# Feed-forward up and down projections in plain f32 on two 64-column tiles, 68 streamed columns in place of 100, and a ring of eleven weight slots

## The chip, the cores and the metric

The kernel runs on the 8 cores of one Trainium2 chip (two dies of four cores). Each core computes 64 of the 512 positions on its own and loads all weights itself; the cores exchange nothing. The metric is the device time in microseconds of the slowest core.

## The reference

One layer of a hybrid decoder, all in f32, causal along 512 positions of 1024 channels. Cut to what is computed:

```python
proj = x @ w_in                                   # 1024 -> 7 x 1024
lru_gate, lru_in, sc_b, sc_c, sc_h, g_lru, g_sc = split(proj)
u = causal_dwconv(lru_in, 4 taps) + b
h = rg_lru(u)                                     # gates from u, then a linear scan over positions
y_lru = (gelu(lru_gate) * h) @ w_lru_out
y_sc = (sc_b * causal_dwconv(sc_c * sc_h, 3 taps)) @ w_sc_out
merged = sigmoid(g_lru + b0) * y_lru + sigmoid(g_sc + b1) * y_sc
x = layer_norm(ALPHA * x + merged @ w_mix_out)
...                                               # cross-attention, 4 heads, 256 memory tokens
x = layer_norm(ALPHA * x + att @ w_xo)
gate = causal_dwconv(x @ w_ffn_gate, 3 taps) + b  # 1024 -> 3072
ffn = (gelu(gate) * (x @ w_ffn_up)) @ w_ffn_down  # 3072 -> 1024
x = layer_norm(ALPHA * x + ffn)
```

## The kernel before

**Work of a core.** The recurrence needs all positions up to the core's own, so its input projection and its gates run over 512 columns (`lru_input`, `lru_gates`, lines 576 and 588). Everything else is needed at the core's 64 positions and at up to 4 ahead of them (`T64`, `T66`, `T68`); these projections stream the last `WIN` = 100 positions of a window.

**Weights.** All weights are cut into 184 tiles of 128 x 1024 f32 (0.5 MB) in the order of use, and SyncE loads them in pairs (1 MB, here called w 0 to w 91, in the table `LOADS`) into a ring of `SLOTS` = 10 slots. Two more slots (`MORE`) join at position `JOIN` = 46 of the list, which is w 43, in the memory of the mixer's own buffers; that first load therefore waits until `merged` is whole (line 486). Each load waits on SyncE for `tile_done`, TensorE's count of finished tiles, to pass the two tiles that its slot held; SyncE's queue is in order, so all later loads stand behind it. Two loads of the memory tokens (1 MB each) are issued by ScalarE behind the mixer.

**Stages, in TensorE's order.** The mixer has eight channels; each is one recurrence input tile (24 matmuls of 512 columns), six tiles of the other inputs (`window_tiles`, line 565), and the two recurrence gates, which need the low part of u from VectorE. Then come the two output projections (`N_SCO`, `N_LO`; the second needs `gh`, the end of the recurrence), the mixing projection and a layer norm, the queries, the attention, and its output projection with the second norm. Two tiles behind each norm are folded: they stream 68 columns of `dev_gain` (line 647). The feed-forward part has `NSEG` = 6 segments of 4 gate, 4 up and 4 down tiles; the tiles of a segment stand in the stream as gate(s), up(s), down(s-1), and the last down tiles come last.

**Two forms of matmul.** `tile` (line 535) and `columns` (line 529) multiply in plain f32: the weight block is stationary, in two halves of 64 columns that go to two column tiles of the array, and 100 columns of activations stream. A matmul in f32 shows up as two records in the profile. The recurrence, the scores and the feed-forward up and down projections use the type f32r, on operands split into a high and a low part: in `ffn_up` (line 724) and `ffn_down` (line 748) the split activations are stationary (64 high and 64 low columns), and 512 or 256 columns of the high and then of the low part of the weights stream. The split of a weight tile is a copy on ScalarE (`split`, line 837) and a subtraction on VectorE (`split`, line 1078), into `w_hi` and `w_lo`, which hold eight tiles. The two halves of a product are added at the end by a matmul with `twice`: in `ffn_up_turn` (line 737), which also turns up around, and in `out_sum` (line 779).

**The feed-forward chain.** ScalarE reads the gate, VectorE adds the taps, ScalarE applies gelu; `hidden` (line 1270) multiplies by the turned up projection into `hf`, and `h_hi` and `hidden_rest` split it. In each segment TensorE does gate, up, half of the previous segment's down tiles, the turn, and the other half (lines 785 to 800).

## Time and profile before

| what | value |
|---|---|
| three runs | 366.34, 368.15, 365.51 us; median 366.34 us |
| profiled execution, device time | 366.62 us |
| its span on the slowest core (core 5) | 364.6 us |
| spans of the eight cores | 354.7 to 364.6 us |
| mean granted clock of the cores | 0.959 to 0.985 |

The span is the time from the first to the last instruction of a core; the device time has 2.0 us more around it. The times of single rows are from core 5. PE is TensorE's matmuls, PEld its weight loads, DVE VectorE, ACT ScalarE, SP SyncE. Matmuls overlap: the time of one record is longer than the distance to the next one, and a row that merges many records gives the time from the first's start to the last's end.

### The profile page before, as it was taken

How to read it: one execution, taken by the hardware profiler on the slowest of the kernel's cores; microseconds unless marked ns; L12 is line 12 of the kernel's file. 1: busy time of each engine (PE TensorE's matmuls, PEld its weight loads, DVE VectorE, ACT ScalarE, POOL GpSimd, SP SyncE). 2: the span in 40 equal slices, each digit the busy share in tenths (PEclk: the TensorE clock that was granted, in tenths of full speed). 3: DMA queues.
4: the chain of work that ended last, by engine and by line, in shares of the span. 5: the costliest groups of instructions: out<-in, count | busy, mean ns of one | idle time of the engine just before them, and what ended most of it. 6: DMA issues, size and time to landing. Idle time of an engine off the chain costs nothing.

```text
span 364.6 us, 10715 instructions; the slowest of 8 cores (354.7 to 364.6 us)
## 1 busy us (share of the span) xinstructions
PE 331.0 (91%) x4836; PEld 301.0 (83%) x4836; DVE 204.2 (56%) x353; ACT 178.5 (49%) x294; POOL 12.9 (4%) x43
## 2 busy tenths in 40 slices
PE   7593999999999999998897997998999999999792
PEld 7493898998989989988887987997889979899581
DVE  2632457576666766652255123107568778786945
ACT  2512837557485662810235222115387587776830
POOL 0060000000000000000020000000300000000000
PEclk9697999999999999999998998999999999999968
DMA  7999999999969577994899999779999999999401
GB/s 172 324 250 334 327 337 342 324 343 333 281 209 294 210 271 219 310 324 191 247 306 345 331 340 344 289 263 309 328 301 329 330 330 340 342 342 357 191 2 29
DMA packets 15501, 103.83 MB, mean 285 GB/s; under 512 B 1760, under 2 KB 1888, under 8 KB 3552
## 3 DMA queue, kind: packets, MB, share of 16 engines
q1 hardware_dynamic: 14704, 100.00, 82.6%
q10 hardware_dynamic: 752, 3.15, 3.2%
q8 instruction: 38, 0.62, 0.7%
q14 instruction: 7, 0.06, 0.1%
HBM read 102.88 MB, written 0.26 MB: 283 GB/s over the span
## 4 chain that ended last, share of the span: by engine, by line
PE 64%; DMA 12%; DVE 11%; ACT 5%; issue 4%; SPq 3%; ACTq 1%; DVEq 0%
PE ps L532 38%; DMA ring<-in_stream 12%; PE ps L546 6%; PE ps L547 6%; PE ps L548 6%; DVE w_lo L1061 5%; PE ps L756 3%; ACT w_hi L841 2%; SPq L497 2%; PE ps L733 1%; PE ps L744 1%; PE ps L768 1%; DVE cg L1294 1%; DVE hst L1136 1%; PE ps L623 1%
## 5 line engine op out<-in xcount | busy, mean ns | idle before, releaser
L532 PE MATMUL ps<-act,ring 128*64 128x100 f32 x1856 | 85.7, 250 | 7.7 <-issue 6.5
L532 PEld LDWEIGHTS ps<-act,ring 128*64 128x64 f32 x1856 | 81.1, 137 | 11.5 <-issue 10.1
L532 PEld LDWEIGHTS ps<-xw,ring 128*64 128x64 f32 x1536 | 67.4, 139 | 9.1 <-DMA ring<-in_stream 6.2
L532 PE MATMUL ps<-xw,ring 128*64 128x100 f32 x1536 | 69.5, 252 | 5.8 <-DMA ring<-in_stream 4.7
L1061 DVE TENSOR_TENSOR w_lo<-ring,w_hi 128x1024 fp32r<-128x1024 f32 x42 | 48.9, 1220 | 21.6 <-ACT w_hi L841 21.6
L841 ACT ACTIVATE w_hi<-ring 128x1024 fp32r<-128x1024 f32 x42 | 41.2, 1046 | 3.7 <-DMA ring<-in_stream 2.3
L546 PE MATMUL ps<-x_hi,lw_hi 128*128 128x512 f32 x64 | 25.8, 403 | 4.9 <-DVE lw_lo L1061 4.9
L1098 DVE SCALAR_TENSOR_TENSOR u<-ps,par,u 128x511 f32<-128x511 f32 (+2 forms) x24 | 18.0, 749 | 14.6 <-ACT u L892 14.0
L547 PE MATMUL ps<-x_lo,lw_hi 128*128 128x512 f32 x64 | 25.6, 400 | 0.0
L548 PE MATMUL ps<-x_hi,lw_lo 128*128 128x512 f32 x64 | 25.6, 400 | 0.0
L756 PE MATMUL ps<-w_hi,h_parts 128*128 128x256 f32 (+1 forms) x60 | 20.1, 353 | 0.0
L733 PE MATMUL ps<-w_hi,x_parts 128*128 128x512 f32 x48 | 19.5, 406 | 0.3 <-DVE x_parts L1061 0.3
L546 PEld LDWEIGHTS ps<-x_hi,lw_hi 128*128 128x128 f32 x64 | 12.5, 196 | 7.8 <-DVE lw_lo L1061 5.1
L756 PE MATMUL ps<-w_lo,h_parts 128*128 128x256 f32 (+1 forms) x60 | 18.9, 341 | 0.0
L733 PE MATMUL ps<-w_lo,x_parts 128*128 128x512 f32 x48 | 18.8, 392 | 0.0
L532 PE MATMUL ps<-act,more 128*64 128x100 f32 x320 | 16.4, 265 | 0.0
L532 PEld LDWEIGHTS ps<-act,more 128*64 128x64 f32 x320 | 15.8, 149 | 0.1
L548 PEld LDWEIGHTS ps<-x_hi,lw_lo 128*128 128x128 f32 x64 | 12.4, 194 | 2.7
L547 PEld LDWEIGHTS ps<-x_lo,lw_hi 128*128 128x128 f32 x64 | 12.4, 195 | 2.7
L1117 DVE TENSOR_SCALAR t_r<-t_r 128x512 f32<-128x512 f32 x8 | 3.4, 426 | 18.9 <-ACT t_r L863 18.9
L756 PEld LDWEIGHTS ps<-w_hi,h_parts 128*128 128x128 f32 x60 | 12.6, 210 | 1.5 <-issue 0.3
L756 PEld LDWEIGHTS ps<-w_lo,h_parts 128*128 128x128 f32 x60 | 12.6, 209 | 1.1
(206 smaller groups left out, 494.4 us busy)
## 6 DMA issues: line engine op xcount, KB each, us to landing
ring<-in_stream SPq DMA_DIRECT2D x82, 1024.0 KB, 15.5
more<-in_stream SPq DMA_DIRECT2D x9, 1024.0 KB, 16.6
ring<-in_xt SPq DMA_DIRECT2D x3, 512.0 KB, 10.7
ring<-in_stream SPq DMA_DIRECT2D x2, 512.0 KB, 9.7
ring<-in_gates SPq DMA_DIRECT2D x2, 512.0 KB, 21.9
mem_t<-in_memt ACTq DMA_DIRECT2D x1, 1024.0 KB, 11.5
mem_n<-in_memn ACTq DMA_DIRECT2D x1, 1024.0 KB, 17.8
mask<-in_masks ACTq DMA_DIRECT2D x1, 512.5 KB, 12.3
```

Source lines behind the costliest of these rows:

```text
L497: sp.dma_start(x_piece(i), xt[k0 // 4][:, c0:c0 + (k1 - k0) * S]).then_inc(x_loaded[i], 16)
L532: ins = mm(o[c:c + COLS], w[:, c:c + COLS], rhs, start=first, stop=last)
L546: mm(o, w[0], t[0], start=first, stop=False)
L547: mm(o, w[0], t[1], start=False, stop=False)
L548: return mm(o, w[1], t[0], start=False, stop=last)
L623: mm(ps[:, bank, 0:N66], ones[:, :], part[:, what, g, :], start=g == 0, stop=False)
L733: last = mm(ps[:, B_U[s % 2], :], x2_parts[:, 2 * j + i, :], w[:, i * HALF:(i + 1) * HALF], start=j == i == 0 and w is parts[0], stop=j == ...
L744: last = mm(ps[:, B_UT, j * OWN:(j + 1) * OWN], up[:, s % 2, j * P:(j + 1) * P], twice[:, :], start=True, stop=True)
L756: last = mm(ps[:, B_DN[i], 0:c1 - c0], h_parts[:, s % 2, j, :], w[:, c0:c1], start=s == j == 0 and w is parts[0], stop=False)
L841: fn(w_hi[:, w % WSL, :], arrived("w", n), ACT.Copy).then_inc(whi_ready, 1)
L1061: v.tensor_tensor(dst, raw, hi.bitcast(F32), ALU.subtract).then_inc(ready, 1)
L1098: tap = v.scalar_tensor_tensor(u[:, c % 2, k:S], ps[:, B_IN, 0:S - k], col(C_CW + 8 * k, c), u[:, c % 2, k:S], ALU.mult, ALU.add)
```

## The change

- `WIN` goes from 100 to 68: every tile of `tile` and of the query turns streams 68 columns.
- The up and down projections take the weights as they lie in the ring, in plain f32. `ffn_up` has 64 columns of activations stationary in each of two column tiles, for the two blocks i of a weight tile, and streams 512 columns of weights into each. `ffn_down` takes the down tiles in pairs, an even one in the lower and an odd one in the upper column tile, with 512 or 256 streamed columns each. The halves are added by `twice` as before.
- The splits of weights, of `x2` and of `hf` go away on ScalarE and VectorE, with their buffers; TensorE waits for the loads of these tiles itself, and `hf` has two buffers, so VectorE waits for the down tiles of two segments earlier.
- `SLOTS` goes from 10 to 11; the launch is given a smaller scratch for dynamic DMAs.

```diff
-WIN = 100
+WIN = 68
...
-SLOTS = 10
+SLOTS = 11
...
             def ffn_up(s):
-                if s == 0:
-                    pe.wait_ge(x2lo_ready, 1)
                 if s >= 2:
                     pe.wait_ge(up_read, s - 1)
                 for j in range(SEG):
-                    parts = split_tile(n_up(s) + j)
+                    n = n_up(s) + j
+                    arrived(n)
                     for i in range(2):
-                        for w in parts:
-                            last = mm(ps[:, B_U[s % 2], :], x2_parts[:, 2 * j + i, :], w[:, i * HALF:(i + 1) * HALF],
-                                      start=j == i == 0 and w is parts[0], stop=j == SEG - 1 and i == 1 and w is parts[1])
+                        last = mm(ps[i * OWN:(i + 1) * OWN, B_U[s % 2], :], x2[:, 2 * j + i, T64],
+                                  at_place("w", n)[:, i * HALF:(i + 1) * HALF], start=j == 0, stop=j == SEG - 1)
                     last.then_inc(tile_done, 1)
...
+            def down(s, j, i):
+                c0, c1 = OUT_COLS[i]
+                o = j % 2 * OWN
+                return mm(ps[o:o + OWN, B_DN[i], 0:c1 - c0], hf[:, s % 2, j, :], at_place("w", n_down(s) + j)[:, c0:c1],
+                          start=s == 0 and j < 2, stop=s == NSEG - 1 and j >= SEG - 2)
+
+            def ffn_down(s, j0):
+
+                if j0 == 0:
+                    pe.wait_ge(hf_ready, s + 1)
+                for j in (j0, j0 + 1):
+                    arrived(n_down(s) + j)
+                for i in range(len(OUT_COLS)):
+                    for j in (j0, j0 + 1):
+                        last = down(s, j, i)
+                        if i == len(OUT_COLS) - 1:
+                            last.then_inc(tile_done, 1)
...
             def ffn_last_down():
 
                 s = NSEG - 1
-                pe.wait_ge(hlo_ready, s + 1)
-                for i, (c0, c1) in enumerate(OUT_COLS):
+                pe.wait_ge(hf_ready, s + 1)
+                for j in range(SEG):
+                    arrived(n_down(s) + j)
+                for i in range(len(OUT_COLS)):
                     for j in range(SEG):
-                        parts = split_tile(n_down(s) + j)
-                        for w in parts:
-                            last = mm(ps[:, B_DN[i], 0:c1 - c0], h_parts[:, s % 2, j, :], w[:, c0:c1],
-                                      start=False, stop=j == SEG - 1 and w is parts[1])
+                        last = down(s, j, i)
                     last.then_inc(dn_done, 1)
...
             def hidden(s):
 
                 dve.wait_ge(fg_ready, s + 1)
                 dve.wait_ge(up_turned, s + 1)
-                v.tensor_tensor(hf[:, :, :], cg[:, s % 2, :, :], ps[:, B_UT, 0:SEG * OWN].rearrange("p (j t) -> p j t", t=OWN),
-                                ALU.mult).then_inc(hf_ready, 1)
+                if s >= 2:
+                    dve.wait_ge(tile_done, n_down(s - 2) + SEG)
+                v.tensor_tensor(hf[:, s % 2, :, :], cg[:, s % 2, :, :],
+                                ps[:, B_UT, 0:SEG * OWN].rearrange("p (j t) -> p j t", t=OWN), ALU.mult).then_inc(hf_ready, 1)
...
-    nc = bacc.Bacc("TRN2", target_bir_lowering=False, num_devices=1)
+    nc = bacc.Bacc("TRN2", target_bir_lowering=False, num_devices=1, dynamic_dma_scratch_size=1024)
```

On TensorE, where the up tiles of a segment end and the down tiles begin, a row reads line, operation, result and operands, shape. Before (x2_parts and h_parts are the split activations, w_hi and w_lo the split weights):

```order
L733 MATMUL ps<-w_hi,x2_parts 128x512
L733 MATMUL ps<-w_lo,x2_parts 128x512
L756 MATMUL ps<-w_hi,h_parts 128x512
L756 MATMUL ps<-w_lo,h_parts 128x512
L756 MATMUL ps<-w_hi,h_parts 128x256
L756 MATMUL ps<-w_lo,h_parts 128x256
```

The same place now, a whole segment (act2 is x2, hf the product; x8 stands for 8 such matmuls):

```order
L515 MATMUL ps<-act2,ring 64x68 x64
L708 MATMUL ps<-ring,act2 64x512 x8
L726 MATMUL ps<-ring,hf 64x512 x2
L726 MATMUL ps<-ring,hf 64x256 x4
L719 MATMUL ps<-twice,up 128x64 x4
```

Where 16 matmuls of 512 columns on 128 rows of result made the up tiles of a segment, there are 8 on 64 rows, and a pair of down tiles has 6 matmuls in place of 12, all of them straight from the ring.

On SyncE, the loads around the join of the two extra slots (128x2048 is a pair of tiles). Before:

```order
L492 DMA ring<-in_gates 128x1024
L487 DMA ring<-in_stream 128x2048 x39
L487 DMA more<-in_stream 128x2048 x2
L487 DMA ring<-in_stream 128x2048 x10
L487 DMA more<-in_stream 128x2048 x2
```

Now:

```order
L475 DMA ring<-in_gates 128x1024
L470 DMA ring<-in_stream 128x2048 x39
L470 DMA more<-in_stream 128x2048 x2
L470 DMA ring<-in_stream 128x2048 x11
L470 DMA more<-in_stream 128x2048 x2
```

The order of the loads is the same; from the join on, a slot comes round after 13 loads in place of 12, and ahead of it after 11 in place of 10.

## Rows read from the trace of the kernel before

**Rows 1.** The page: busy time and share, then tenths and rate in 40 slices.
```profile
PE 331.0 (91%) x4836; PEld 301.0 (83%) x4836; DVE 204.2 (56%) x353; ACT 178.5 (49%) x294; POOL 12.9 (4%) x43
...
DMA  7999999999969577994899999779999999999401
GB/s 172 324 250 334 327 337 342 324 343 333 281 209 294 210 271 219 310 324 191 247 306 345 331 340 344 289 263 309 328 301 329 330 330 340 342 342 357 191 2 29
```
**Rows 2.** The page: all DMA packets of the core.
```profile
DMA packets 15501, 103.83 MB, mean 285 GB/s; under 512 B 1760, under 2 KB 1888, under 8 KB 3552
```
**Rows 3.** Sums by stretch; columns: length, busy by engine, granted clock, load share, GB/s.
```profile
0.00:40.00 40.00, 27.75 (x263) 24.62 (x264) 16.11 (x31) 14.33 (x24) 6.55 (x31) 0.83 0.94 275
40.00:100.00 60.00, 59.76 (x881) 53.64 (x880) 38.19 (x68) 36.01 (x57) 0.00 (x0) 1.00 0.99 327
100.00:172.50 72.50, 70.71 (x1200) 64.95 (x1200) 42.93 (x77) 36.22 (x56) 0.00 (x0) 1.00 0.77 256
...
190.00:236.00 46.00, 40.97 (x632) 39.77 (x631) 15.00 (x36) 13.64 (x32) 0.00 (x0) 0.93 0.97 336
...
276.00:342.00 66.00, 65.17 (x777) 58.06 (x774) 51.90 (x66) 49.14 (x74) 0.00 (x0) 1.00 0.99 339
```
**Rows 4.** Waits of SyncE's queue; columns: us in total, times, longest us.
```profile
SPq L487 <- PE ps L532: 200.5, 60, 21.5
```
**Rows 5.** Timeline of TensorE, one mixer channel; columns: start us, us.
```profile
100.86 0.39 PE L546 MATMUL ps<-x_hi,lw_hi 128*128 128x512 f32 x1
...
106.40 8.46 PE L532 MATMUL ps<-xw,ring 128*64 128x100 f32 x192
...
116.28 0.39 PE L546 MATMUL ps<-x_hi,lw_hi 128*128 128x512 f32 x1
```
**Rows 6.** Timeline of TensorE, folded tiles behind the second norm.
```profile
261.26 1.34 PE L532 MATMUL ps<-dev_gain,more 128*64 128x68 f32 x38
```
**Rows 7.** Groups of instructions by form, the same folded tiles.
```profile
L532 PE MATMUL ps<-dev_gain,more 128*64 128x68 f32 x64 | 2.6, 226 | 0.0
```
**Rows 8.** Timelines of ScalarE and VectorE in the same mixer channel.
```profile
108.15 0.76 ACT L892 ACTIVATE u<-ps,par 128x512 f32<-128x512 f32 x1
...
111.96 0.69 DVE L1061 TENSOR_TENSOR u_lo<-u,u_hi 128x512 fp32r<-128x512 f32 x1 [0.70 <-ACT u_hi L898]
```
**Rows 9.** Timeline of TensorE at the start.
```profile
34.12 2.93 PE L532 MATMUL ps<-xw,ring 128*64 128x100 f32 x32 [4.74 <-DMA ring<-in_stream]
...
38.88 0.39 PE L546 MATMUL ps<-x_hi,lw_hi 128*128 128x512 f32 x1
```
**Rows 10.** Timelines of TensorE and VectorE behind the mixer.
```profile
147.20 11.31 PE L532 MATMUL ps<-act,ring 128*64 128x100 f32 x256
159.05 2.76 PE L532 MATMUL ps<-act,ring 128*64 128x100 f32 x58 [0.54 <-DVE act L1170]
...
172.31 0.23 DVE L1183 TENSOR_TENSOR act<-pre,sg_sc 128x66 f32<-128x66 f32 x1
```
**Rows 11.** Chain of work: two down tiles, then the four up tiles of a segment.
```profile
300.61 1.93 PE ps L756 x12
...
308.19 3.89 PE ps L733 x16
```
**Rows 12.** The page: VectorE's splits of the feed-forward weights.
```profile
L1061 DVE TENSOR_TENSOR w_lo<-ring,w_hi 128x1024 fp32r<-128x1024 f32 x42 | 48.9, 1220 | 21.6 <-ACT w_hi L841 21.6
```
**Rows 13.** The weight loads of line 487, from issue to landing.
```profile
DMA to landing us min/median/max: 6.0/15.7/33.3
```
**Rows 14.** Chain of work: attention's values, last down tiles, sums over halves.
```profile
233.54 12.96 PE ps L532 x297
...
352.28 3.76 PE ps L768 x24
356.04 1.02 PE ps L783 x2
```
**Rows 15.** Sums by stretch, columns as in rows 3.
```profile
30.00:40.00 10.00, 5.88 (x43) 5.15 (x44) 4.94 (x9) 4.36 (x8) 0.00 (x0) 0.66 1.01 346
```

More of the change, by code:

```diff
@@ L134, in place @@
     return slot, tile % CH * TW, 16 * count
-WSL = 8
-SPLIT = [n_up(0) + i for i in range(SEG)]
-for _s in range(1, NSEG):
-    SPLIT += [n_up(_s) + i for i in range(SEG)] + [n_down(_s - 1) + i for i in range(SEG)]
-SPLIT += [n_down(NSEG - 1) + i for i in range(SEG)]
 C_CW, C_CB, C_BR, C_BI, C_LAM, C_SW, C_BM, C_LN = 0, 32, 40, 48, 56, 64, 88, 104
@@ L746, in ffn_up_turn @@
                 last.then_inc(up_turned, 1)
-            def ffn_down(s, js=range(SEG)):
-                if js[0] == 0:
-                    pe.wait_ge(hlo_ready, s + 1)
-                for j in js:
-                    parts = split_tile(n_down(s) + j)
-                    for i, (c0, c1) in enumerate(OUT_COLS):
-                        for w in parts:
-                            last = mm(ps[:, B_DN[i], 0:c1 - c0], h_parts[:, s % 2, j, :], w[:, c0:c1],
-                                      start=s == j == 0 and w is parts[0], stop=False)
-                    last.then_inc(tile_done, 1)
+            def down(s, j, i):
[13 more added lines that the diff above has]
+                            last.then_inc(tile_done, 1)
             def ffn_last_down():
                 s = NSEG - 1
-                pe.wait_ge(hlo_ready, s + 1)
-                for i, (c0, c1) in enumerate(OUT_COLS):
+                pe.wait_ge(hf_ready, s + 1)
+                for j in range(SEG):
+                    arrived(n_down(s) + j)
+                for i in range(len(OUT_COLS)):
                     for j in range(SEG):
-                        parts = split_tile(n_down(s) + j)
-                        for w in parts:
-                            last = mm(ps[:, B_DN[i], 0:c1 - c0], h_parts[:, s % 2, j, :], w[:, c0:c1],
-                                      start=False, stop=j == SEG - 1 and w is parts[1])
+                        last = down(s, j, i)
                     last.then_inc(dn_done, 1)
@@ L793, in _ @@
                 if s:
-                    before = 2 if s < NSEG - 1 else 1
-                    ffn_down(s - 1, range(before))
+                    ffn_down(s - 1, 0)
                     ffn_up_turn(s)
-                    ffn_down(s - 1, range(before, SEG))
+                    ffn_down(s - 1, 2)
             ffn_last_down()
@@ L957, in _ @@
                 fn(att[:, half_of(k), T66], quarter(B_ATT[k], T66), ACT.Copy).then_inc(att_ready, 1)
-            for j in range(SEG):
-                split(n_up(0) + j)
             fn(scrap[:, :], ident[:, 0:1], ACT.Sqrt)
@@ L1003, in gelu @@
                 fn(cg[:, s % 2, :, :], cg[:, s % 2, :, :], ACT.Gelu_apprx_tanh).then_inc(fg_ready, 1)
-            for j in range(SEG):
-                split(n_up(1) + j)
             for s in range(NSEG):
-                if s:
-                    h_hi(s - 1)
-                    for j in range(SEG):
-                        split(n_down(s - 1) + j)
                 if s == 0:
@@ L1014, in _ @@
                 read_gate(s)
-                if s == NSEG - 1:
-                    for j in range(2):
-                        split(n_down(s) + j)
                 if s:
@@ L1025, in _ @@
                     fn(resid[i][0:OWN, :], ps[0:OWN, B_UT, :], ACT.Copy, scale=ALPHA).then_inc(resid_ready, 1)
-                if 0 < s < NSEG - 1:
-                    for j in range(SEG):
-                        split(n_up(s + 1) + j)
-            split(n_down(NSEG - 1) + 2)
-            h_hi(NSEG - 1)
-            split(n_down(NSEG - 1) + 3)
             fn(scrap[:, :], ident[:, 0:1], ACT.Sqrt)
@@ L1262, in _ @@
                 v.tensor_copy(z[:, e, PAD:PAD + ROWS], ps[:, B_Z[e], 0:ROWS]).then_inc(z_dve, 1)
-            for j in range(SEG):
-                split(n_up(0) + j)
             layer_norm(1)
             unfold(1, N_FFN, gs[:, 0, 0:FOLD, :])
-            dve.wait_ge(x2hi_ready, 1)
-            rest(x2_parts[:, :, OWN:2 * OWN], x2[:, :, T64], x2_parts[:, :, 0:OWN], x2lo_ready)
             def hidden(s):
@@ L1295, in gate_taps @@
                                     ALU.add).then_inc((cg_steps, cg_ready)[i], 1)
-            for j in range(SEG):
-                split(n_up(1) + j)
             for s in range(NSEG):
@@ L1301, in _ @@
                     hidden(s - 1)
-                    hidden_rest(s - 1)
-                    for j in range(SEG):
-                        split(n_down(s - 1) + j)
                 gate_taps(s)
-                if 0 < s < NSEG - 1:
-                    for j in range(SEG):
-                        split(n_up(s + 1) + j)
-            for j in range(2):
-                split(n_down(NSEG - 1) + j)
             hidden(NSEG - 1)
-            split(n_down(NSEG - 1) + 2)
-            hidden_rest(NSEG - 1)
-            split(n_down(NSEG - 1) + 3)
             for i, (c0, c1) in enumerate(OUT_COLS):
```

34 lines of the change are left out of this document (1 added, 33 removed).

## The prediction

> **What bounds the kernel now.** I read the page first, then the work by stages, then the waits of the load queue. The page says that TensorE is busy 91% of the span and that the load engines are at nine tenths or more in most slices, with dips in two places [rows 1]. So two resources are nearly full, and the question is which one is left when the other gets shorter. 103.83 MB are moved [rows 2]. By stages [rows 3] the core moves 275 GB/s up to 40 us, 327 GB/s from 40 to 100 us, only 256 GB/s from 100 to 172.5 us, 336 GB/s from 190 to 236 us, and 339 GB/s from 276 to 342 us at a load share of 0.99. The weak stretch is the second half of the mixer, where TensorE is busy without a break (70.71 of 72.5 us): the ring is full and SyncE's queue stands before a slot that TensorE has not released, 200.5 us in total and 21.5 us at the longest [rows 4]. Before 172 us TensorE sets the pace, behind 276 us the loads nearly do.
>
> **The change part by part, TensorE first.** The 124 projections with 100 streamed columns go to 68. A channel of the mixer took 15.42 us, from 100.86 to 116.28; six such tiles are 192 records in 8.46 us [rows 5]. The folded tiles stream 68 columns already: 38 records in 1.34 us, 226 ns a record [rows 6, 7]. Without one record's own 0.23 us at the end, that is 8.23/191 = 43 ns and 1.11/37 = 30 ns a record, so 32 records are 1.38 and 0.96 us a tile. 0.42 us a tile is saved; 0.25 us if the end is counted into every record, 0.44 us if time goes by columns alone. I take 0.42, since the two rows are alike in all but the columns.
>
> In the mixer six tiles save 2.5 us, so a channel could take 12.9 us. Another chain is then late: the low part of u, which the gate matmuls need, is ready at 111.96 + 0.69 = 112.65 us, 6.25 us behind the start of the six tiles at 106.40, and these now end after 5.8 us. Of the 6.25 us, 1.75 us is ScalarE, which reaches u only at 108.15 [rows 8]. So a channel takes between 12.9 us (ScalarE gets there earlier) and 13.3 us; I take 13.1. The first channel is fed by loads: TensorE waits 4.74 us until 34.12 us, and channel 1 starts at 38.88 us [rows 9]; with a shorter tile in between, 38.1 us. Seven channels on, at 38.1 + 7 x 13.1 = 129.8 us, the mixer's matmuls are done, where they were at 147.20 us. The recurrence's tail comes next: the second output projection waits for gh, 11.85 us behind (147.20 to 159.05). The first output projection in front of it shrinks from 11.31 to 7.7 us and gains nothing, since gh is late anyway. From its start to the last piece of merged it was 13.49 us (159.05 to 172.54), now 8 x 0.42 less, 10.1 us [rows 10]. So merged is whole at 129.8 + 11.85 + 10.1 = 151.8 us in place of 172.5.
>
> Behind it 60 tiles save 25 us. The plain f32 pairs have no row. An up tile was 3.89/4 = 0.97 us and a down tile 1.93/2 = 0.97 us [rows 11]. Pairs of 64-column tiles run beside one another (192 records of about a quarter of a microsecond in 8.46 us), 86 ns a pair at 100 columns, thus 441 ns at 512, and two pairs, or 0.88 us, a tile. If two tiles with different moving data went one after the other it would be 1.76 us; less than 0.88 us no row supports. I take 0.88, by the nearest row: 48 tiles save 4 us, and the upper end would cost 38 us. With the splits 48.9 us of VectorE go [rows 12], as many instructions of ScalarE, and the waits for them. Two waits are new. VectorE waits before hf for the down tiles of two segments earlier; the taps of the next gate stand behind it, but those tiles were done a whole segment before, so 0. And TensorE itself now waits for the load of an up or down tile, where ScalarE did; all later matmuls stand behind it. That wait is priced below.
>
> **The loads.** The same bytes are loaded, so this is the term that decides. At 100 us 40 x 275 + 60 x 327 GB/s make 30.6 MB [rows 3]; 0.3 MB of the 103.83 are the output (64 x 1024 f32), so 72.9 MB are left. Without a gap at 336 GB/s they take 217 us and end at 317 us; at 339 it is 315 us, at 327 it is 323 us. Is there no gap? In the mixer a channel needs 3.67 MB, 10.9 us of loading against 13.1 us of TensorE, so the loads stay ahead and the ring's depth decides. The last pair before the join, w 42, is moved when 48.9 MB are (43 pairs of 1.05 MB, 3.8 MB of x, gate blocks, parameters and mask), at 100 + 18.3/0.336 = 154.5 us; its slot is released by the first output projection at about 137 us. The next load waits for merged; a load lands 6.0 us after its issue at best [rows 13], 3.1 of which are its own transfer, so an issue by 151.6 us leaves no gap. Mine is at 151.8. Later, the matmuls of the attention's values start at 203 us (233.54 before, 61.0 us behind merged, less 22 x 0.42 [rows 14]). By then the loads are 8 pairs ahead, of 13 slots; before, they had filled all 12. TensorE's path from merged to the last down projection was 179.7 us (172.54 to 352.28); less 25 and 4 it ends at about 303 us, 14 us ahead of the loads, so its gain there is hidden. The eleventh slot costs nothing and is worth 0 to 3 us: only the lead at the join could use it. [...]
>
> [...]
>
> **The end.** The last down projection takes all four tiles after the last landing: 4 x 0.88 = 3.5 us. From the start of the last sums over halves, 356.04 us, to the end of the span at 364.6 us it is 8.6 us [rows 14], unchanged. TensorE will have waited about 2 x 3.1 - 1.8 = 4.5 us just before it; after the 4.74 us wait at the start [rows 9] the stretch from 30 to 40 us was granted 0.66 of the clock, so a part at the low level [rows 15]. Between 12.1 us (high level) and 15.6 us (all low) I take 14.5. Sum: 317 + 14.5 = 331.5 us of span. The profiled execution took 366.62 us at a span of 364.6, so 2.0 us lie around it: 333.5 us. It stands 0.3 us above the median of the three runs, so no correction.
>
> **The rivals.** *The mixer does not get shorter*, because ScalarE and VectorE, and not the tiles, set its 15.4 us. For: u waits for ScalarE [rows 8], and both work through a long chain per channel. Against: TensorE has no idle time there [rows 3]. Then the mixer ends at 38.1 + 7 x 15.4 = 145.9, merged at 167.9, and the join opens a gap of 16.3 us: 350 us.
> *The plain pairs run one after the other*, as two tiles with different moving weights. For: each 100-column pair has the same moving columns. Against: each of them is an instruction with a stream of its own. The 44 tiles ahead of the last down projection take 0.88 us more each, TensorE's path ends at 303 + 39 = 342 us, the last tiles take 7; with 8.6 and 2.0 it is 360 us.
> *Faster loads*: without TensorE's stalls the stream runs at 357 GB/s, as in one slice of [rows 1]. Against: 66 us at a load share of 0.99 show 339 [rows 3]. 72.9 MB in 204 us: 320.5 us.
> *Slower: the clock stays low in the feed-forward part.* TensorE now waits for a load in each pair of tiles, 1.8 us of work to 3.1 us of loading, and a wait of 4.74 us has cost it its clock before [rows 9, 15]. The part starts when the folded tiles end, at 262.60 us before [rows 6], 90 us behind merged, less 38 x 0.42: at 226 us. Its 93.4 us up to 356.04 hold 77 us of tiles (22 at 1.38, 48 at 0.97), so 16 us are other matmuls and waits. Now the tiles are 22 x 0.96 + 48 x 0.88 = 63 us; at the low level 126, to 368 us, and with 8.6 and 2.0 it is 379 us. It is slower from the point where four fifths of that work are at the low level. Against: from 40 us on every long stretch of busy TensorE stands at 0.93 to 1.00 [rows 3], so a slow TensorE, with no more waits, would be granted the high level again.
> [...]
>
> **How the numbers follow.** Forecast (loads without a gap) 0.77, with its own range from 325 us (346 GB/s, as from 30 to 40 us [rows 15], short end) to 341 us (327 GB/s, long end). Mixer unshortened 0.08, partly so 0.03 (to some 345 us); faster loads 0.05; serial pairs 0.04; low clock 0.03. The range from 325 to 345 us leaves 0.20 out: faster loads, the full mixer case, serial pairs and the low clock. A difference of about 1% can be told from none (the three runs of before spread over 0.7%). Faster by over 1%: all but the low clock and half of the serial pairs, which lie near the bound if one more term is short, 0.95. Within 1%: 0.02. Slower: 0.03.
>
> **What would show it.** The load share near 0.99 in every stretch from 40 us to about 317 us; merged whole at about 152 us; a channel of the mixer in 13.1 us; 64x512 records in pairs, 0.88 us a tile; TensorE idle before most feed-forward tiles, its releaser a load. It is wrong if loads pause for over 5 us between 100 and 300 us, if the last load lands well before the last down projection starts, or if the saturated rate is outside 327 to 346 GB/s.

## The result and the profile after

The changed kernel takes 349.57 us (median of four runs, 348.83 to 350.26), the kernel before 366.13 us beside it: a ratio of 0.9538 with an interval of 0.9496 to 0.9580. It is faster, but 16 us slower than the 333.5 us forecast and outside the range of 325 to 345 us. The profiled execution took 350.26 us at a span of 348.1 us on core 4; the other cores span 339.8 to 344.7 us.

The page of after, with the lines that answer to [rows 1, 2], its fetch queue, its chain and its costliest group:

```profile
PE 296.4 (85%) x4836; PEld 243.0 (70%) x4836; DVE 145.4 (42%) x298; ACT 130.2 (37%) x239; POOL 13.0 (4%) x43
...
PEclk9997889999998999898998989897888888888886
DMA  7999999999999899991999999999999999999701
GB/s 150 286 354 303 340 328 342 328 334 332 345 336 333 282 298 276 330 336 52 301 311 337 337 330 353 331 328 330 315 281 348 324 352 332 331 344 348 281 2 30
DMA packets 15500, 103.82 MB, mean 298 GB/s; under 512 B 1760, under 2 KB 1888, under 8 KB 3552
...
q8 instruction: 38, 0.62, 0.7%
...
PE 79%; issue 9%; DMA 5%; SPq 3%; DVE 2%; ACT 1%; DVEq 0%
...
L515 PE MATMUL ps<-act,ring 128*64 128x68 f32 x1984 | 74.9, 243 | 17.7 <-issue 17.4
```

TensorE went from 331.0 to 296.4 us, VectorE from 204.2 to 145.4. What has grown is "issue", idle time in which TensorE waits for nothing that the profile shows: 9% of the chain in place of 4%, and 17.4 us in front of one group. By stretch, columns as in [rows 3]:

```profile
40.00:100.00 60.00, 55.19 (x903) 47.73 (x903) 40.80 (x71) 38.40 (x60) 0.00 (x0) 0.97 1.00 336
100.00:150.00 50.00, 45.77 (x936) 40.80 (x934) 36.67 (x66) 30.45 (x47) 0.00 (x0) 0.93 0.95 307
150.00:172.00 22.00, 15.93 (x452) 15.36 (x446) 4.37 (x11) 1.91 (x3) 0.78 (x2) 0.92 0.67 217
172.00:190.00 18.00, 12.99 (x319) 12.29 (x315) 10.13 (x22) 8.41 (x17) 1.94 (x3) 0.92 0.99 315
190.00:236.00 46.00, 36.09 (x674) 34.96 (x670) 8.82 (x24) 9.44 (x26) 0.00 (x0) 0.92 0.99 336
236.00:276.00 40.00, 37.31 (x558) 27.65 (x560) 12.28 (x34) 9.98 (x27) 3.65 (x7) 0.79 0.98 317
276.00:327.00 51.00, 51.00 (x682) 34.34 (x680) 7.79 (x21) 10.82 (x28) 0.00 (x0) 0.81 0.99 345
```

The load share is 0.95 or more from 40 us on, except in 150 to 172 us (0.67). Against the 336 GB/s of the forecast, the 307 GB/s from 100 to 150 us cost 4.3 us of loading and the 217 GB/s behind them 7.8 us. TensorE is idle for 6 us of 22 in that second stretch and for 10 of 46 from 190 to 236 us. Behind 276 us it has no idle time at all on this core, at a granted clock of 0.81.

Timelines of TensorE and VectorE at the four milestones that [rows 10, 14] gave for before:

```profile
136.92 6.13 PE L515 MATMUL ps<-act,ring 128*64 128x68 f32 x187
144.96 1.27 PE L515 MATMUL ps<-act,ring 128*64 128x68 f32 x34 [1.92 <-issue]
...
161.91 0.23 DVE L1127 TENSOR_TENSOR act<-pre,sg_sc 128x66 f32<-128x66 f32 x1
...
224.13 5.25 PE L515 MATMUL ps<-z,ring 128*64 128x68 f32 x169
```

The mixer's matmuls are done at 136.92 (147.20 before, forecast 129.8), merged is whole at 162.14 (172.54, forecast 151.8), the values start at 224.13 (233.54, forecast 203). The two stretches in between were 25.34 and 61.00 us long and are now 25.22 and 61.99: behind the mixer the shorter tiles have gained nothing. The next view shows why. It is TensorE's timeline from the first norm through the query projections, where short tiles follow one another without long matmuls between them; an idle stretch is called a hole below:

```profile
178.56 0.82 PE L515 MATMUL ps<-dev_gain,ring 128*64 128x68 f32 x21 [1.90 <-issue]
179.21 3.36 PE L515 MATMUL ps<-act,ring 128*64 128x68 f32 x107
185.68 0.86 PE L515 MATMUL ps<-act,ring 128*64 128x68 f32 x21 [3.11 <-issue]
186.32 4.99 PE L515 MATMUL ps<-act,more 128*64 128x68 f32 x106
192.92 0.87 PE L515 MATMUL ps<-act,more 128*64 128x68 f32 x22 [1.60 <-issue]
193.57 3.30 PE L515 MATMUL ps<-act,ring 128*64 128x68 f32 x105
200.58 0.73 PE L515 MATMUL ps<-act,ring 128*64 128x68 f32 x9 [3.72 <-issue]
```

The holes come every 127 or 128 records (21 + 107, 21 + 106, 22 + 105). 128 records with their 128 weight loads are 256 instructions. Queue q8, of the kind "instruction" in the page, moved 38 packets of 16 KB; TensorE's queue has 9737 instructions (2 x 4836 and 65 that wait or drain), which is 38.0 times 256. Counted along this queue, 139 of the 150 holes of over 0.3 us that are put down to issue, on all eight cores, stand at the same place of every 256 instructions, give or take one; in the kernel before it is 55 of 55. So q8 is TensorE's own program, in pieces of 128 records, and the page counts its packets on the same 16 DMA engines as the loads. Its packets in the trace start at 183.45, 190.52 and 198.16 us, about 5 us behind the first record of the piece that runs (178.56, 185.68, 192.92), take 1 us, and the next piece starts 1.2 to 1.5 us later. From hole to hole it is 7.12, 7.24 and 7.66 us; over all cores the 65 pieces with a hole at both ends have a median of 7.0 us. Such a piece has 3.8 us of work at 68 columns and 5.5 at 100, so the kernel before met the same pace (24 such pieces, also 7.0 us), with holes of 6.0 to 13.4 us a core at the ends of pieces behind 40 us; after has 28 to 36 us.

### The profile page after: what moved, and what is told of

Read it like the earlier page. It is cut to its first block, busy times and chain, and to the rows that moved or that the text cites. A ratio compares the mean times of both kernels' runs of the same rounds, so it can differ in the third digit from the quotient of the medians.

```text
span 348.1 us, 10560 instructions; the slowest of 8 cores (339.8 to 348.1 us)
## 1 busy us (share of the span) xinstructions
PE 296.4 (85%) x4836; PEld 243.0 (70%) x4836; DVE 145.4 (42%) x298; ACT 130.2 (37%) x239; POOL 13.0 (4%) x43
## 4 chain that ended last, share of the span: by engine, by line
PE 79%; issue 9%; DMA 5%; SPq 3%; DVE 2%; ACT 1%; DVEq 0%
PE ps L515 39%; PE ps L726 8%; PE ps L529 7%; PE ps L708 7%; PE ps L530 7%; PE ps L531 7%; DMA ring<-in_stream 5%; PE ps L719 2%; SPq L480 1%; SPq L475 1%; PE ps L606 1%; SPq L486 1%; SPq L470 1%; PE ps L756 1%; DVE stats L1251 0%
## 5 line engine op out<-in xcount | busy, mean ns | idle before, releaser
L515 PE MATMUL ps<-act,ring 128*64 128x68 f32 x1984 | 74.9, 243 | 17.7 <-issue 17.4
L515 PEld LDWEIGHTS ps<-act,ring 128*64 128x64 f32 x1984 | 72.3, 156 | 21.5 <-issue 20.2
L515 PE MATMUL ps<-xw,ring 128*64 128x68 f32 x1536 | 49.0, 225 | 6.1 <-DMA ring<-in_stream 3.8
L515 PEld LDWEIGHTS ps<-xw,ring 128*64 128x64 f32 x1536 | 47.2, 139 | 9.6 <-DMA ring<-in_stream 4.8
L708 PE MATMUL ps<-ring,act 128*64 128x512 f32 x88 | 24.2, 699 | 0.0
L726 PE MATMUL ps<-ring,hf 128*64 128x256 f32 (+1 forms) x108 | 20.6, 528 | 0.0
L726 PEld LDWEIGHTS ps<-ring,hf 128*64 128x64 f32 x108 | 9.0, 156 | 10.0 <-issue 7.5
L530 PEld LDWEIGHTS ps<-x_lo,lw_hi 128*128 128x128 f32 x64 | 12.9, 201 | 2.8
L1010 DVE TENSOR_TENSOR lw_lo<-ring,lw_hi 128x1024 fp32r<-128x1024 f32 x8 | 9.8, 1220 | 2.4 <-ACT lw_hi L814 2.4
L515 PE MATMUL ps<-act,more 128*64 128x68 f32 x192 | 8.8, 262 | 2.1 <-issue 1.6
L814 ACT ACTIVATE lw_hi<-ring 128x1024 fp32r<-128x1024 f32 x8 | 8.4, 1050 | 5.8 <-DMA ring<-in_stream 5.8
```

Of the source, the lines that this page charges most:

```text
L515: ins = mm(o[c:c + COLS], w[:, c:c + COLS], rhs, start=first, stop=last)
L530: mm(o, w[0], t[1], start=False, stop=False)
L708: last = mm(ps[i * OWN:(i + 1) * OWN, B_U[s % 2], :], x2[:, 2 * j + i, T64], at_place("w", n)[:, i * HALF:(i + 1) * HALF], start=j == 0, s ...
L726: return mm(ps[o:o + OWN, B_DN[i], 0:c1 - c0], hf[:, s % 2, j, :], at_place("w", n_down(s) + j)[:, c0:c1], start=s == 0 and j < 2, stop=s ...
L814: fn(lw_hi[:, c % 2, :], arrived("w", n_lru(c)), ACT.Copy).then_inc(lwhi_ready, 1)
L1010: v.tensor_tensor(dst, raw, hi.bitcast(F32), ALU.subtract).then_inc(ready, 1)
```

## The experiments

Theory A: the fetches of these pieces, slow behind full load engines, set TensorE's pace in dense stretches of short matmuls. Rivals: B, the plain tiles bring most of the gain; C, the holes are TensorE's own (a limit on dense short matmuls); L, the pause at the join is the miss. In the list below, "tail" is the time from a core's last landing to the end of its span. The slowest of eight cores can lie several us above the others (348.1 us in after, 339.8 to 344.7 the rest), so means over the cores stand beside it in places. The numbers in brackets behind a time are its ratio to the kernel before, run beside it, and the 95% interval.

**Each half of the change alone.** First the kernel before with the shorter window:

```diff
-WIN = 100
+WIN = 68
```

> The kernel before with 68 streamed columns alone; the f32r splits of the up and down tiles and the ring of ten slots stay. Theory A (TensorE's instructions are fetched in pieces of 128 matmul records over the load engines, about 7 us a piece while these are full, and a stretch that runs through a piece faster waits): the idle time put down to issue rises from 14 us to about 30 us as in the changed kernel, merged is whole at about 162 us, and the time is 348 to 354 us, since the loads and the fetches, not the splits, set it. Rival B (the plain f32 up and down tiles bring most of the gain): 356 us or more, with merged still near 162 us.

Then the changed kernel with the window of before:

```diff
-WIN = 68
+WIN = 100
```

> The changed kernel with 100 streamed columns again: plain f32 up and down tiles and eleven slots alone. Theory A: pieces of 128 records take 5.5 us or more of TensorE's time again, so idle time put down to issue is back at 12 to 16 us, merged is whole at 170 to 173 us, the gap in the loads at the join is back at some 14 us, and the time is 358 to 365 us. Rival B (the plain tiles bring the gain): 354 us or less.

Measured: 358.44 us (0.9836, 0.974 to 0.9932) and 356.17 us (0.9734, 0.967 to 0.9798). Merged came at 158.5 to 165.1 us with the short window and at 167.2 to 171.6 with the long one, near what A expected, but on the time A was wrong twice and B once: the parts come to 7 and 9 us, together the 16 us of the whole change. Of the second part 6 us are the tail: 19.0 us in the mean of the eight cores before, 19.5 with the short window alone, 12.9 with the plain tiles alone, 14.8 in the changed kernel.

**The join.**

```diff
-JOIN = 46
+JOIN = 50
```

> The changed kernel with the two extra slots joined four loads later, so that four loads no longer wait for merged. The load share from 150 to 172 us rises from 0.67 to 0.95 or more in either theory, and merged stays at about 162 us or comes a little later. Theory L (the pause of about 6 us in the loads is added to the end in full): 343 to 345 us. Theory A (the attention is paced by instruction fetches and cannot use loads that are further ahead; the ring fills up instead): 346 to 349 us, and SyncE's waits for TensorE grow by several us.

Measured: 350.85 us (0.9561, 0.9485 to 0.9636), no difference from the changed kernel; A's range, too, ended 2 us short of it. Sums by stretch of this run:

```profile
150.00:172.00 22.00, 17.18 (x455) 16.89 (x453) 3.48 (x10) 1.49 (x2) 0.00 (x0) 0.82 0.99 330
210.00:236.00 26.00, 23.80 (x326) 23.30 (x326) 5.15 (x16) 4.37 (x14) 0.00 (x0) 0.73 0.56 195
```

The pause is gone from the join and stands in 210 to 236 us instead, where the scores and the softmax release no slot: the loads were further ahead, the attention was not, and the ring was full. SyncE's waits for the projections grew from 175.7 to 189.1 us. L falls.

**Fewer bytes, same instructions.**

```diff
-sp.dma_start(slot_of(slot), src[kind][i])
+n = CH * TW if before is None else TW
+sp.dma_start(slot_of(slot)[:, 0:n], src[kind][i][:, 0:n])
```

> The changed kernel, but every load into a slot that was filled before moves the first of its two tiles only (0.5 MB of 1 MB); the second tile of each pair then computes on what the slot held, so this part of the result is not the reference's. TensorE's instructions are the same, and the load engines have spare time. Theory A: the idle time put down to issue falls from 31 us to under 8 us, stretches of 128 records of 68 columns follow one another without the 1 to 4 us holes, merged is whole by 152 us, and the feed-forward part starts before 235 us (253 in the changed kernel). Rival C (the holes are TensorE's own, a limit on dense short matmuls or on its issue): 25 us or more of such idle time stays.

Measured: 322.35 us in one run; merged at 150.4 to 155.5 us, the first up tile at 232.6 to 242.8 us, and 12 to 18 us of holes at the ends of pieces, more than expected. Where they are is the answer. A timeline and sums by stretch of its slowest core:

```profile
143.16 15.10 PE L516 MATMUL ps<-act,ring 128*64 128x68 f32 x416 [3.66 <-DVE act L1115]
...
161.84 2.20 PE L516 MATMUL ps<-act,ring 128*64 128x68 f32 x40 [2.35 <-issue]
```

```profile
143.00:158.00 15.00, 14.84 (x414) 14.87 (x416) 4.04 (x12) 1.49 (x2) 0.00 (x0) 0.81 0.15 51
159.00:193.00 34.00, 22.27 (x527) 20.66 (x522) 13.82 (x31) 10.89 (x23) 2.72 (x5) 0.90 0.98 302
```

416 short records, over three pieces, run without a hole while the load share is 0.15, and a fetch there starts 0.3 us behind its piece's first record (151.61 for 151.28). Behind the join the engines are full for a while (0.98), the holes are back, and TensorE is idle for 12 of 34 us. (The clock column is a mean here, of stretches at 1.00 and at 0.50.) So within one run the holes come and go with the load share: A holds, and C falls. From the end of the mixer to merged it is 20 to 22.5 us here, as the forecast's 22.

**Fewer instructions, same bytes.**

```diff
-COLS = 64
+COLS = 128
```

> The changed kernel with one tile of 128 columns in place of two of 64 for each matmul of a projection, so that TensorE has some 2000 matmul records and as many weight loads fewer for the same columns. Theory A: a piece of 128 records lasts twice as long or more, and the holes at its ends fall to under 8 us a core, whatever a tile costs. Rival C (holes belong to short dense matmuls): they stay at 25 us or more. The tile's own cost is not known: 16 records at 68 columns are 0.96 us if the streams alone count, and 3.2 us if each record pays a weight load of 0.2 us (128x128) in full; the time is then between 338 us (streams) and far above 400 us (weight loads).

Measured: 389.46 us in one run, with 2788 records. The page's fetch queue and chain, and a timeline of TensorE:

```profile
q8 instruction: 22, 0.36, 0.4%
...
PE 89%; DMA 6%; SPq 2%; DVE 1%; issue 0%; ACT 0%; DVEq 0%
```

```profile
99.79 8.54 PE L515 MATMUL ps<-xw,ring 128*128 128x68 f32 x75
```

2788 records are 21.8 pieces, and there are 22 fetches. TensorE's holes of over 0.3 us behind 40 us sum to 2.3 us on every core, whatever ends them (31 to 46 us in the changed kernel). But a wide record takes 8.54/75 = 0.114 us, a tile of 16 records 1.82 us in place of 0.96: the price is more than the gain.

**What a fetch waits for.** Two kernels with smaller transfers, each load issued in 2 or 4 parts (columns, then partitions), and one with at most two loads under way:

```diff
-sp.dma_start(slot_of(slot), src[kind][i])
+for part in range(PARTS):
...
+    sp.dma_start(slot_of(slot)[p, c], src[kind][i][p, c])
```

> The changed kernel with each load of a pair of tiles issued as two transfers of 0.5 MB (column halves, 4 KB rows in place of 8 KB); bytes and order are the same. Theory A, with fetches that take turns with the loads' packets: the fetch of the next piece starts 3 us or less behind the piece's first record (4.4 to 5.3 us in the changed kernel), the holes at the ends of pieces fall from 27 to 39 us a core to 15 us or less, merged is whole at 154 to 157 us, and the time is 340 to 346 us. Rival D (a fetch waits behind all that is queued, however it is cut): holes and merged as in the changed kernel, 347 to 352 us.

> As the run with two transfers, but each load is issued as four transfers of 0.25 MB (column halves by partition halves). Theory A with turns: the fetch starts 2 us or less behind the piece's first record, holes of 8 us or less a core, merged whole at 152 to 155 us, 337 to 344 us, unless the smaller transfers cost load rate. Rival D: holes as in the changed kernel, 347 to 352 us.

```diff
+if at >= 16:
+    kind2, i2 = LOADS[at - 2]
+    sp.wait_ge(*loaded(kind2, CH * i2))
 sp.dma_start(slot_of(slot), src[kind][i])
```

> The changed kernel, but from the eleventh load of weights on a load is issued only when the one two ahead of it has landed, so that no more than two (2 MB) are queued. Rival D (a fetch waits behind all that is queued): the fetch of the next piece starts 3 us or less behind the piece's first record (median 4.1 us over all pieces in the changed kernel) and the holes shrink by half or more. Theory A with turns (a fetch waits for the packet that is moving, however many stand behind): median 3.8 us or more, holes as they were. The load rate falls somewhat in either case, since two loads hardly cover the 6 us from issue to landing: 350 to 375 us.

Measured: 357.86 us (0.9743, 0.9697 to 0.9789), 464.25 us (443.24 to 471.85, no interval), and 378.14 us (one run): all three slower than the changed kernel, and outside the ranges that had been given. From a piece's first record to the start of the fetch, the median over all pieces is 3.9 us with two parts, 5.2 with four and 3.8 with two loads under way, 4.1 in the changed kernel; no holes went. Cutting costs load rate (238 GB/s from 40 to 100 us with four parts), and so does the limit (292 GB/s). So the wait is not set by the number of loads queued alone (rival D of the expectations falls), nor by the length of a transfer alone. What does set it stays open.

**The eleventh slot.**

```diff
-SLOTS = 11
+SLOTS = 10
```

> The changed kernel with ten ring slots in place of eleven. The loads' end comes 168 to 170 us behind merged in every kernel with this join; with one slot less the pause at the join starts one load earlier. If the pause is added to the end: 350 to 353 us (some 3 us more). If the eleventh slot was worth nothing: 348 to 350 us.

Measured: 352.10 us (0.9623, 0.9594 to 0.9653), 2 to 3 us more than the changed kernel's 349.57 us (0.9538). That lies within the forecast's 0 to 3 us for the slot, but a later run of the changed kernel, on another chip, came to 0.9578 (0.9519 to 0.9637), so the difference is not clear of the noise.

**A kernel without holes at the full load rate.** Fewer instructions only where they are dense, behind the mixer and ahead of the feed-forward part. The first try changed the width inside a tile:

```diff
+N_WIDE = N_FFN + FOLD
...
-    for c in range(0, P, COLS):
-        ins = mm(o[c:c + COLS], w[:, c:c + COLS], rhs, start=first, stop=last)
+    cols = P if wide else COLS
+    for c in range(0, P, cols):
+        ins = mm(o[c:c + cols], w[:, c:c + cols], rhs, start=first, stop=last)
...
+def wide(n, k):
+    return N_SCO <= n < N_WIDE and k % 2 == 1
```

A second kernel of this kind has `JOIN = 50` as well.

> The changed kernel; in the projections behind the mixer and ahead of the feed-forward part (and in the two folded tiles there) every second of a tile's eight blocks is one matmul of 128 columns in place of two of 64: 24 records a tile in place of 32, the result the same. By the runs so far a wide block costs 0.228 us and a pair of narrow ones 0.12 us, so a tile takes 1.39 us of TensorE; a piece of 128 records then lasts 5.3 tiles or 7.4 us, just over the 7.0 us that a fetch takes. Theory A: few holes are left between 140 and 250 us; these some 56 tiles take 1.4 us each in place of 1.75 us (a fetch's pace), 20 us less; the first up tile starts at 233 to 240 us (248 to 256 in the changed kernel), merged is whole some 2 to 4 us earlier. The loads, which still pause at the join, then end 2 to 4 us earlier with merged: 344 to 348 us. Rival C (holes belong to short dense matmuls and stay): 0.43 us a tile on top, 24 us of TensorE more, 360 us or more.

> The kernel with every second block 128 columns wide, and the extra slots joined four loads later. Theory A with theory L behind it: with the attention no longer paced by fetches the ring does not fill up, the load share stays at 0.95 or more from 150 to 236 us as well, the last load lands 6 to 10 us earlier than in the changed kernel (318 to 324 us in place of 325 to 330), and the time is 336 to 342 us. If the loads are bound by their rate and other pauses alone: 345 us or more.

Measured: 493.73 us (1.35, 1.3427 to 1.3572) and 494.05 us. Sums by stretch of the first:

```profile
150.00:200.00 50.00, 50.00 (x287) 37.92 (x288) 2.47 (x7) 1.20 (x1) 0.00 (x0) 0.50 0.17 56
```

287 records in 50 us at a granted clock of 0.50: 4.2 us a tile of 24 records, where 1.39 was reckoned. The clock fell to 0.50 at 145.4 us on this core, stayed there for 160 us, and was there again for 75 us from 326.3 us. That is not all: a pair of blocks took 1.04 us, where its two parts by themselves are some 0.70 us at that clock (an estimate: at clock 1.00 the narrow part takes 0.96/8 = 0.12 us and the wide one 2 x 0.114 = 0.228 us, each taken twice for 0.50), so by that estimate two changes between two column tiles and one cost 0.34 us. What took the clock down no run separates, and since TensorE became slower than the fetches, these two runs say nothing about A.

Then whole tiles changed width two by two, once with each join:

```diff
-    return N_SCO <= n < N_WIDE and k % 2 == 1
+    return N_SCO <= n < N_WIDE and n % 4 >= 2
```

> The changed kernel; behind the mixer and ahead of the feed-forward part, whole tiles change their width two by two: two tiles of 64-column pairs (32 records, 0.96 us), two of 128-column matmuls (16 records, 1.82 us), the result the same. In the run that changed the width inside a tile the pair of widths took 1.04 us at the low clock against 0.70 us for its two parts, so a change of width costs up to 0.17 us; here there is one per two tiles. A tile then takes 1.39 + 0.09 = 1.48 us, and a piece of 128 records 6.5 to 8.2 us. Theory A (holes are fetches): holes of 12 us or less a core after 40 us, first up tile at 237 to 246 us, merged whole at 156 to 160 us, and with the pause at the join still there 344 to 348 us. If changing widths lowers the granted clock again whatever the grouping: above 380 us.

> The same with the extra slots joined four loads later. If TensorE's late attention (holes) is what kept the earlier loads of the later join from helping: load share 0.95 or more from 150 to 236 us, last load at 319 to 325 us, 337 to 343 us. If other pauses bind: 345 us or more.

They ran on a chip where before takes 374.27 us, and took 348.12 and 342.98 us, too scattered for an interval (345 to 367 and 342 to 370 us). From 140 to 250 us their granted clock was 0.98 and 0.99 (means of eight cores, 0.95 to 1.00), so whole tiles of changing width did not take it down there. So the second was run again on another chip with the changed kernel beside it, and once with a twelfth slot:

> The changed kernel once more, as the measure for the two runs beside it on the same chip: 0.945 to 0.96 of the time of before on this chip, whichever it is.

> Tiles of changing width and the later join once more, beside the changed kernel. If the fetches and the pause that they uncovered at the join are the whole miss of the prediction, it comes within 2 us of the predicted 333.5 us on a chip where before takes 366 us, 12 to 16 us faster than the changed kernel beside it. If they are half of it: 338 us or more there, under 11 us faster.

> The same with a twelfth ring slot, which the space freed by the change still holds. The load share from 210 to 236 us, 0.83 with eleven slots since the ring is full while the scores release no slot, rises to 0.9 or more; one load more fits ahead, worth 0 to 3 us: 331 to 335 us where the kernel beside it takes 334.

Measured on one chip: the changed kernel 349.37 us (0.9578, 0.9519 to 0.9637), wide tiles by halves 345.24 us (0.9473, 0.9416 to 0.953), the same with twelve slots 343.30 us (0.9396, 0.9329 to 0.9464). With eleven slots, holes of over 0.3 us behind 40 us sum to 19 to 22 us a core in place of 40 to 44, yet the gain is 4 us where 12 to 16 were expected if the fetches were the whole miss; the kernel with twelve slots missed its 331 to 335 us as well. From merged to the first up tile it takes 88.7 us in place of 91.2 (means of eight cores): 28 tiles are wide, and 0.86 us for each of them, 24 us, is about what the holes gave back (22 us a core). To tell the ring and the join from the holes, two more:

```diff
-SLOTS = 11
+SLOTS = 12
-JOIN = 46
+JOIN = 50
```

> The changed kernel, all tiles in 64-column pairs again, with twelve ring slots and the later join. The kernel with wide tiles and the same slots took 0.940 of before, the changed kernel 0.954 and 0.958. If the wide tiles give nothing (their longer streams cost what the holes did) and the slot and the join are the gain: 0.935 to 0.945 of before. If the wide tiles are the gain: 0.95 to 0.96.

The other is the same with every fourth tile wide:

```diff
+    return N_SCO <= n < N_WIDE and n % 4 == 3
```

> Twelve slots and the later join with every fourth tile wide in place of two of four: a tile is 1.18 + 0.09 us of TensorE and 28 records, four tiles take 5.1 us and 112 records against 6.1 us of fetching, so holes of about 1 us a piece return in dense stretches. If wide tiles are a plain exchange of stream for holes, 0.935 to 0.945 of before as with half or none; if the half went too far, 1 to 3 us faster than with half (0.93 to 0.937).

Measured side by side: 348.11 us (0.9524, 0.9469 to 0.9579) without wide tiles, 339.15 us (0.9278, 0.9231 to 0.9324) with every fourth one wide. The ring and the join give 1 to 2 us, which is within the noise. Fewer instructions where they are dense give 9 us more by the slowest core and 6 us in the mean of all cores over four executions each (341.0 and 334.9 us), more than either case of the last expectation. The chain of the first, and its timeline in the query projections:

```profile
PE 77%; issue 10%; DMA 5%; SPq 3%; DVE 2%; ACT 1%; DVEq 0%
```

```profile
186.75 4.00 PE L515 MATMUL ps<-act,ring 128*64 128x68 f32 x127 [2.68 <-issue]
193.50 3.95 PE L515 MATMUL ps<-act,ring 128*64 128x68 f32 x127 [2.75 <-issue]
200.62 0.87 PE L515 MATMUL ps<-act,ring 128*64 128x68 f32 x22 [3.17 <-issue]
```

The chain of the second, and its sums by stretch:

```profile
PE 83%; DMA 6%; issue 5%; DVE 2%; SPq 2%; ACT 1%; DVEq 0%
```

```profile
40.00:150.00 110.00, 102.30 (x1861) 90.18 (x1860) 78.57 (x138) 71.51 (x111) 0.00 (x0) 1.00 1.00 332
150.00:236.00 86.00, 79.98 (x1397) 76.51 (x1396) 26.72 (x65) 20.58 (x47) 4.02 (x8) 0.94 1.00 333
236.00:300.00 64.00, 63.51 (x844) 43.34 (x844) 14.07 (x41) 16.93 (x44) 2.35 (x4) 0.81 1.00 333
```

Here the loads run at a share of 1.00 from 40 to 300 us, as the forecast had it; the last load lands at 317.1 to 322.5 us (forecast 317). The fetches were 38 and are 36, which is 4612 records by 128. Holes fall from 38.6 to 22.9 us a core and 14 wide tiles cost 12 us, so the exchange alone would give 4 us. TensorE's time at the low clock (0.50) falls with the holes, from 36 to 25 us in the mean of the cores (22 us before, 35 in the changed kernel): that may be the rest of the gain, but no run separates it. From merged to the first up tile it takes 84.3 us in place of 90.1. This kernel is the fastest of those that compute the reference's result.

## Why the prediction was wrong

| step of the prediction | forecast | measured on core 4 |
|---|---|---|
| tile of 68 columns | 0.96 us | 0.95 us (192 records in 5.90) |
| channel of the mixer | 13.1 us | 12.8 to 17.1, mean 14.6 us |
| mixer's matmuls done | 129.8 us | 136.9 us |
| from there to merged whole | 22.0 us | 25.2 us |
| values start | 203 us | 224.1 us |
| up tile in plain pairs | 0.88 us | 0.90 at clock 1.00, 1.05 at 0.81 |
| last load lands | 317 us | 329.95 us (325.0 to 330.2) |
| tail | 14.5 us | 18.1 us (12.2 to 15.4 on the others) |

The step that failed is the first term of the sum: the time of a tile was right, but "0.42 us a tile is saved" was counted for all 124 tiles as if streams were all that TensorE waits for. The supply of instructions has a pace of its own, 7.0 us for 128 records at full load engines, which is 1.75 us for a tile of 32 records in a run of short tiles, at 68 and at 100 columns alike. That price stood in the trace of before, as idle time put down to "issue", and was not read. Its chain, and its timeline in the query projections with a hole 128 records behind another:

```profile
PE 64%; DMA 12%; DVE 11%; ACT 5%; issue 4%; SPq 3%; ACTq 1%; DVEq 0%
...
188.96 0.82 PE L532 MATMUL ps<-dev_gain,ring 128*64 128x68 f32 x21 [0.58 <-issue]
189.82 5.25 PE L532 MATMUL ps<-act,ring 128*64 128x100 f32 x107
197.01 1.16 PE L532 MATMUL ps<-act,ring 128*64 128x100 f32 x21 [1.95 <-issue]
```

*In the mixer* the tiles stand between long matmuls, and a clean channel was 12.8 us, even below the forecast. But a run of 192 short records holds a whole piece or more, and three channels met a hole. Sums by stretch of a channel with one, a clean one, and another with one:

```profile
41.50:58.60 17.10, 14.55 (x225) 12.49 (x224) 10.32 (x19) 9.08 (x14) 0.00 (x0) 0.90 0.99 334
58.60:71.40 12.80, 12.80 (x223) 11.30 (x222) 9.34 (x17) 9.54 (x15) 0.00 (x0) 1.00 1.01 337
...
99.80:116.20 16.40, 14.78 (x225) 12.45 (x224) 11.46 (x21) 9.96 (x16) 0.00 (x0) 0.90 1.00 334
```

The first is 4.3 us longer at 2.55 us of idle time; the rest is the clock, which stands at 0.50 for 3.4 us right behind the hole (mean 0.90; a matmul of 512 columns there takes 0.63 us in place of 0.39). So these holes cost TensorE's time and then some of its clock. Seven channels took 101.75 us where the forecast had 91.7. Part of that was hidden by luck: channel 1 began at 35.17 us, since the loads of the first channel kept TensorE waiting less than in before (3.8 us in place of 4.7), and the forecast had 38.1.

*Behind the mixer* nothing was gained up to the values, as the milestones show, where the forecast took off 3.4 and 9.2 us. Merged was 10 us late, so the loads paused at the join for 6 us, the forecast's own condition ("an issue by 151.6 us leaves no gap"); in before, after and the two halves of the change the last load lands 165 to 175 us behind merged, on every core. (On the eight cores of after the pause is 3.0 to 7.9 us.) The later join showed that the pause is not the cause by itself.

*The end.* Plain pairs do run side by side, and the tail is 13.7 us in the mean of the four cores that never had a clock of 0.81 (19.0 in before); on cores 2 and 3 the chain of work ends with the last load and the last down tiles, as forecast. One core takes 3.60 us for four up tiles, another at the lower clock 4.20 (TensorE's timeline on core 2, the chain of waits on core 4):

```profile
301.17 3.60 PE L708 MATMUL ps<-ring,act 128*64 128x512 f32 x16
```

```profile
325.47 4.20 PE ps L708 x16
```

On cores 0, 1, 4 and 5 the granted clock went to 0.81 from 216 or 236 us to the last 5 us (but for 3.4 us at 0.50 on cores 0 and 4); core 4, which began its feed-forward part late as well, had no idle time left there, and TensorE, not the loads, ended the span. The sum of the miss on this core is 13.0 us for the last load and 3.6 us for the tail. But the clock is not what the median rests on: in the second profile of the changed kernel no core had 0.81, and that execution took 348.25 us. Of the rivals, the low clock in the feed-forward part named a place where this core did lose time, with the wrong depth and cause: 0.81, with TensorE not waiting at all.

Fewer instructions gave back 6 us (mean of the cores) to 9 us (slowest core) of the 16, at a price in wide tiles that is in that figure. What the rest divides into (holes left in the mixer, the wide tiles, the clock of 0.81, the slowest of eight cores) is not separated. In that kernel, at a load share of 1.00, the last load still lands up to 5.5 us behind the forecast, at 333 GB/s in place of 336.

## What to carry to other kernels

In these traces, idle time put down to "issue" that comes back every 128 matmul records was the instruction fetch. Where you see this pattern, count the records, divide by 128, and set the pace of the fetches, measured under full load engines (7.0 us a piece here), against the streams of a piece before crediting shorter streams. Here a piece of 3.8 us of work met that pace of 7.0 us, and fewer, wider matmuls in whole tiles brought 6 us (mean of the cores) to 9 us (slowest core); a width that changed inside a tile cost 144 us. The right share was found by trial (none 348.1, a quarter 339.2, a half 343.3 us). And when a stall at one place is taken away, look where the ring next fills up: the pause at the join only moved.

## What the runs showed that was not expected

- A granted clock of 0.8125 (0.81 in the views), a third level beside 1.00 and 0.50, came to pairs of cores within 0.3 us of one another and then, but for falls to 0.50 of 3.4 to 10.2 us, stayed to the last 5 us (to the last 14 and 25 us on cores 5 and 4 with the later join): cores 0, 1, 4, 5 after, cores 4 to 7 with the later join, cores 4 and 5 with twelve slots and with every fourth tile wide, none in the profile of before and in the second one of the changed kernel. In the first two runs with whole tiles of changing width it came on all cores in spells of 3 to 34 us and went again. With every fourth tile wide it cost little: 335.6 us on its cores, 330.0 to 334.6 us on the others. With twelve slots alone its cores took 344.9 and 346.5 us, the others 336.1 to 340.7 us. In after it took no whole die: cores 0, 1, 4 and 5 had it and cores 2, 3, 6 and 7 not. What sets it off was not settled.
- Loads cut into 4 KB rows of half the partitions fell from 336 to 238 GB/s from 40 to 100 us (464 us in all).
- Alternating widths inside a tile cost 144 us, by the changes of width and the clock together.
